# Eight instead of seven chunks in the split input projection, and another order of the work ahead of the attention jobs

### What does this kernel compute?

```python
h = rmsnorm(x, mix_norm[layer])
proj = h @ w_in[layer]                      # 1024 x 5560
(sb_q, sb_k, sb_v, n_q, n_kc, n_vc, n_ks, n_vs, n_kw, n_vw, n_g,
 m_cq, m_ckv, m_kr, gate_logits) = jnp.split(proj, split_points, axis=-1)   # gate_logits: the last 3072 columns
y_sb = stick_breaking_attention(sb_q, sb_k, sb_v) @ sb_w_o[layer]
y_nsa = native_sparse_attention(...) @ nsa_w_o[layer]      # compressed k and v, and a bias by distance
y_mla = multi_head_latent_attention(...) @ mla_w_o[layer]
g = jax.nn.sigmoid(gate_logits + b_gate[layer]).reshape(B, S, N_MIXERS, D)
merged = g[:, :, 0] * y_sb + g[:, :, 1] * y_nsa + g[:, :, 2] * y_mla
x = x + merged @ w_out[layer]

# stick breaking, per block of queries
z = jnp.einsum('bqhd,bkhd->bhqk', qb, k) * scale
log_stay = jnp.where(causal, jax.nn.log_sigmoid(-z), 0.0)
after = lax.cumsum(log_stay, axis=3, reverse=True) - log_stay
w = jnp.where(causal, jnp.exp(jax.nn.log_sigmoid(z) + after), 0.0)
# compression of keys and values
jax.nn.silu(flat @ w1) @ w2
```

### Which lines change?

Chunk 7 joins the split projection; chunk 8 takes its place as the fp32 chunk ahead of the jobs, one tile in front of the compression and one behind it; chunks 9 and 10 stay between the job steps. Ahead of the jobs the order of each engine changes: the stick scores and their Abs, Exp and Ln come first and the compression after them; VectorE sums the squares of both latent tiles ahead of the stick scores and scales the heads behind them; the first layer's bias flips move ahead of the compressed output. Stick scores, flips, stick sums get their banks from a group of four. The weights' slots are dealt in another order, and the semaphores of the value and stick outputs become those of their banks (left out here).

```diff
@@ -29,7 +29,7 @@
...
 BGATE_LO = 32
-SPLIT_CHUNKS = 7
+SPLIT_CHUNKS = 8
 IN_HALVES = 2 * SPLIT_CHUNKS
@@ -50,7 +50,7 @@
...
-LATE_UNITS = [(c, t) for c in (8, 9, 10) for t in range(NT)]
+LATE_UNITS = [(c, t) for c in (9, 10) for t in range(NT)]
 LATE_STEPS = STEPS - 1
@@ -61,7 +61,7 @@
...
-    banks = {"turn": (0, 1), "proj": (2, 3), "score": (4, 5), "outp": (6, 7), "wide": (2, 3, 4, 5)}
+    banks = {"turn": (0, 1), "proj": (2, 3), "score": (4, 5), "outp": (6, 7), "wide": (2, 3, 4, 5), "stick": (4, 5, 6, 7)}
     turns, count, plan = {kind: 0 for kind in banks}, [0] * 8, {}
@@ -84,14 +84,15 @@
...
         use("proj", [(L, w, t) for t in range(NT) for w in ("uq", "ukv")])
-        use("proj", [(L, "c1"), (L, "c1t")] + [(L, "proj", 7, t) for t in range(NT)] + [(L, "c2")])
+        use("proj", [(L, "proj", 8, 0), (L, "c1"), (L, "c1t"), (L, "proj", 8, 1), (L, "c2")])
         use("proj", [(L, "proj", *LATE_GATES[s]) for s in sorted(LATE_GATES)])
         use("proj", [(L, "y", t, h, m) for t in range(NT) for h in range(2) for m in range(3)])
-        use("score", [(L, "z", h) for h in range(4)] + [(L, "S", h) for h in range(4)])
+        use("stick", [(L, "z", h) for h in range(4)])
+        if L == 0:
+            use("stick", [(L, "flip", h) for h in range(8)])
+        use("stick", [(L, "S", h) for h in range(4)])
         use("score", [(L, "sc", i) for i in range(NT)] + [(L, "s", j, half) for j in range(len(JOBS)) for half in range(2)])
         use("wide", [(L, "out", t, h) for t in range(NT) for h in range(2)])
-        if L == 0:
-            use("outp", [(L, "flip", h) for h in range(8)])
         use("outp", [(L, "sbo", hp) for hp in range(2)] + [(L, "mlao", i, 0) for i in range(NT)])
@@ -102,13 +103,14 @@
...
     for L in range(DEPTH):
-        seq += [(L, "in", c) for c in range(SPLIT_CHUNKS)] + [(L, "small"), (L, "w1", 0), (L, "w1", 1)]
-        slots += [0, 1, 2, 0, 1, 2, 0] + [1, 2, 3]
-        seq += [(L, "in", c) for c in range(SPLIT_CHUNKS, 11)] + [(L, "wo", 0), (L, "wo", 1), (L, "wout", 0), (L, "wout", 1)]
-        slots += [0, 1, 2, 3] + [0, 1, 2, 3]
+        seq += [(L, "in", c) for c in range(SPLIT_CHUNKS)] + [(L, "small"), (L, "w1", 0), (L, "in", 8), (L, "w1", 1)]
+        s0, s1, s2 = (0, 1, 2) if L == 0 else (2, 0, 1)
+        slots += [s0, s1, s2, s0, s1, s2, s0, s1] + [s2, s0, s1, 3]
+        seq += [(L, "in", c) for c in range(9, 11)] + [(L, "wo", 0), (L, "wo", 1), (L, "wout", 0), (L, "wout", 1)]
+        slots += [s0, 3] + [s1, s2, s0, 3]
         if L == 0:
             seq += [(L, kind, g) for kind, g in DENSE_CHUNKS]
-            slots += [m % RING for m in range(len(DENSE_CHUNKS))]
+            slots += [(1, 2, 0, 3)[m % RING] for m in range(len(DENSE_CHUNKS))]
     assert len(seq) == len(slots)
...
@@ -452,7 +457,7 @@
...
                 elif kind in ("small", "w1"):
-                    bank_written(sp, (L, "c2"))
+                    bank_written(sp, (L, "c2" if kind == "small" else "c1"))
                 elif kind == "wo":
@@ -746,7 +751,7 @@
...
                     act(ngate[:, t, :], proj[:, t, NG:NG + 24], ACT.Exp, scale=-1.0).then_inc(ng_exp, 1)
-                projection_out(L, 6, 0)
+                projection_out(L, SPLIT_CHUNKS - 1, 0)
                 mixer_inputs_0(1)
@@ -761,8 +766,14 @@
...
-                    act_e.wait_ge(*((head_sums, NT * L + NT) if t == 0 else (mla_sums, NT * L + 1)))
-                    act(tmp[:, 0:768], mqk[:, t, :, :].rearrange("p h d -> p (h d)"), ACT.Square).then_inc(mla_sq, 1)
+                    act_e.wait_ge(head_sums, NT * L + NT)
+                    act(tmp[:, 768 * t:768 * t + 768], mqk[:, t, :, :].rearrange("p h d -> p (h d)"), ACT.Square).then_inc(mla_sq, 1)
+                act_e.wait_ge(stick_z, L + 1)
+                act_e.wait_ge(mla_sums, NT * L + NT)
+                link(act(stick_tmp[:, :, :], stick, ACT.Abs))
+                link(act(tmp, tmp, ACT.Exp, scale=-1.0))
+                act(tmp, tmp, ACT.Ln, bias=1.0).then_inc(stick_ln, 1)
+                projection_out(L, 8, 0)
                 key = (L, "c1")
@@ -770,13 +781,6 @@
...
                 act(ce[:, :, :], ch[:, :, :], ACT.Exp, scale=-1.0).then_inc(ch_exp, 1)
-                projection_out(L, 7, 0)
-
-                act_e.wait_ge(stick_z, L + 1)
-                act_e.wait_ge(mla_sums, NT * L + NT)
-                link(act(stick_tmp[:, :, :], stick, ACT.Abs))
-                link(act(tmp, tmp, ACT.Exp, scale=-1.0))
-                act(tmp, tmp, ACT.Ln, bias=1.0).then_inc(stick_ln, 1)
                 for t in range(NT):
@@ -789,8 +793,7 @@
...
                     key = (L, "sbo", hp)
-                    act_e.wait_ge(stick_out, 2 * L + hp + 1)
-                    nc.scalar.copy(yT[:, hp, :], ps[:, bank(key), 0:SEQ]).then_inc(bank_free[bank(key)], 1)
+                    read_out(key, yT[:, hp, :], ps[:, bank(key), 0:SEQ])
                 for s in range(STEPS):
...
@@ -1097,11 +1097,13 @@
...
+            def latent_sums(L, t):
+                dve.wait_ge(mla_sq, NT * L + t + 1)
+                V.tensor_reduce(msum[:, t, :], tmp[:, 768 * t:768 * t + 768].rearrange("p (h d) -> p h d", d=MQ), AX.X,
+                                ALU.add).then_inc(mla_sums, 1)
+
             def latent_heads(L, t):
                 m = mqk[:, t, :, :]
-                dve.wait_ge(mla_sq, NT * L + t + 1)
-                V.tensor_reduce(msum[:, t, :], tmp[:, 0:768].rearrange("p (h d) -> p h d", d=MQ), AX.X,
-                                ALU.add).then_inc(mla_sums, 1)
                 dve.wait_ge(mla_rstd, NT * L + t + 1)
@@ -1153,43 +1155,49 @@
...
                 link(V.reciprocal(flat, flat))
-                projection_out(L, 6, 1)
+                projection_out(L, SPLIT_CHUNKS - 1, 1)
                 turned_mixer_inputs(L, 1)
...
                 for t in range(NT):
-                    latent_heads(L, t)
-
-
+                    latent_sums(L, t)
                 for t in range(NT):
...
                     bank_read(dve, (L, "ukv", t))
-                def stick_scores(h):
+                for h in range(4):
                     key = (L, "z", h)
...
                                            in1=stick_mask[:, :], op0=ALU.mult, op1=ALU.add).then_inc(bank_free[bank(key)], 1)
-                stick_scores(0)
-                stick_scores(1)
+                for h in range(4):
+                    bank_read(dve, (L, "z", h))
+                link(V.tensor_copy(cmax[0:1, 0:1], ones[0:1, 0:1]))
+                dve.sem_inc(stick_z, 1)
+                for t in range(NT):
+                    latent_heads(L, t)
+                dve.wait_ge(stick_ln, L + 1)
+                V.scalar_tensor_tensor(out=stick_tmp[:, :, :], in0=stick, scalar=0.0, in1=stick_tmp[:, :, :],
+                                       op0=ALU.max, op1=ALU.add).then_inc(stick_sp, 1)
+
+                def bias_out_of(heads_):
+                    for h in heads_ if L == 0 else ():
+                        key = (0, "flip", h)
+                        bank_written(dve, key)
+                        V.tensor_copy(bias[:, h, :], ps[:, bank(key), 0:384]).then_inc(bank_free[bank(key)], 1)
...
                                 ALU.add).then_inc(ch_ready, 1)
+                bias_out_of(range(4))
                 dve.wait_ge(ch_exp, L + 1)
...
                 V.tensor_tensor(ch[:, :, :], ch[:, :, :], ce[:, :, :], ALU.mult).then_inc(ch_act, 1)
-                stick_scores(2)
-                stick_scores(3)
-                bank_read(dve, (L, "z", 2))
-                bank_read(dve, (L, "z", 3))
-                link(V.tensor_copy(cmax[0:1, 0:1], ones[0:1, 0:1]))
-                dve.sem_inc(stick_z, 1)
-                projection_out(L, 7, 1)
+                projection_out(L, 8, 1)
                 V.tensor_copy(head_rows.rearrange("p (h n) -> p h n", h=8),
@@ -1198,13 +1206,11 @@
...
                 V.tensor_reduce(ksum[0:N_CMP, :], csq[0:N_CMP, :, :], AX.X, ALU.add).then_inc(ck_sums, 1)
+                bias_out_of(range(4, 8))
                 dve.wait_ge(ck_rstd, L + 1)
...
-                dve.wait_ge(stick_ln, L + 1)
-                V.scalar_tensor_tensor(out=stick_tmp[:, :, :], in0=stick, scalar=0.0, in1=stick_tmp[:, :, :],
-                                       op0=ALU.max, op1=ALU.add).then_inc(stick_sp, 1)
                 key = (L, "kct")
@@ -1217,15 +1223,11 @@
...
                                     ALU.subtract).then_inc(bank_free[bank(key)], 1)
-                bank_read(dve, (L, "S", 2))
-                bank_read(dve, (L, "S", 3))
+                for h in range(4):
+                    bank_read(dve, (L, "S", h))
                 dve.sem_inc(stick_t, 1)
                 if L == 0:
-                    for h in range(8):
-                        key = (0, "flip", h)
-                        bank_written(dve, key)
-                        V.tensor_copy(bias[:, h, :], ps[:, bank(key), 0:384]).then_inc(bank_free[bank(key)], 1)
-                    for h in (6, 7):
```

(55 more changed lines are left out.)

### What did one profiled run look like?

How to read it: one execution, slowest core, us unless ns; L and a number is a source line. 1 busy time by engine, 2 the same in 40 slices (tenths; PEclk the granted TensorE clock), 3 DMA queues, 4 the chain that set the end, 5 groups by cost and what they waited for, 6 DMA issues and landing times.

```text
span 1761.6 us, 18800 instructions
## 1 busy us (share of the span) xinstructions
PE 1689.7 (96%) x7714; PEld 1308.3 (74%) x7714; DVE 1269.0 (72%) x1141; ACT 1002.5 (57%) x925; POOL 60.7 (3%) x88
## 2 busy tenths in 40 slices
PE   6989998999989899989999999999999999999997
PEld 5855557888878555578888888888888888888885
DVE  4555455544356354669898998998988989989886
ACT  3414434434244244337777777777777777777773
POOL 1010000000001000000000000000000000000010
PEclk9999999999989999989999999999999999999998
DMA  7525317544443272469999999999999999999991
GB/s 269 194 96 191 96 50 261 183 176 143 144 160 114 96 239 96 147 261 366 372 368 385 364 375 382 361 381 378 363 389 372 368 386 368 374 380 364 383 336 56
DMA packets 205491, 475.08 MB, mean 270 GB/s; under 512 B 7099, under 2 KB 21025, under 8 KB 205400
## 3 DMA queue, kind: packets, MB, share of 16 engines
q1 hardware_dynamic: 201620, 462.76, 72.5%
q0 software_dynamic: 2624, 9.44, 1.4%
q10 hardware_dynamic: 1156, 1.61, 0.3%
HBM read 468.01 MB, written 5.79 MB: 269 GB/s over the span
## 4 chain that ended last, share of the span: by engine, by line
PE 86%; DVE 8%; ACT 2%; issue 2%; POOL 1%; DMA 1%; DVEq 0%; SPq 0%; ACTq 0%
PE ps L2021 59%; PE ps L1657 7%; PE ps L1685 5%; PE ps L1954 3%; PE ps L1692 2%; DVE w_lo L1415 2%; PE ps L2034 2%; PE ps L1972 1%; ACT w_hi L914 1%; PE ps L1792 1%; PE ps L1778 1%; PE ps L1825 1%; DMA arena<-in_w_in_dram 1%; PE ps L1979 1%; DMA arena<-in_dense_w_gate_dram 0%
## 5 line engine op out<-in xcount | busy, mean ns | idle before, releaser
L1415 DVE TENSOR_TENSOR w_lo<-arena,w_hi 128x2048 fp32r<-128x2048 f32 (+1 forms) x366 | 828.8, 2274 | 184.0 <-ACT w_hi L914 183.2
L914 ACT CAST w_hi<-arena 128x2048 fp32r<-128x2048 f32 (+1 forms) x366 | 694.2, 1897 | 231.2 <-PE ps L2021 231.1
L2021 PE MATMUL ps<-w_hi,e_hi 128*128 128x512 f32 x896 | 356.5, 398 | 1.5 <-DVE e_lo L1499 1.5
L2021 PE MATMUL ps<-w_hi,e_lo 128*128 128x512 f32 x896 | 350.9, 392 | 0.0
L2021 PE MATMUL ps<-w_lo,e_hi 128*128 128x512 f32 x896 | 241.3, 391 | 0.0
L2021 PEld LDWEIGHTS ps<-w_lo,e_hi 128*128 128x128 f32 x896 | 168.2, 188 | 37.3
L2021 PEld LDWEIGHTS ps<-w_hi,e_hi 128*128 128x128 f32 x896 | 168.4, 188 | 36.5 <-issue 1.6
L2021 PEld LDWEIGHTS ps<-w_hi,e_lo 128*128 128x128 f32 x896 | 168.4, 188 | 35.5
L2021 PE MATMUL ps<-w_hi,a_hi 128*128 128x512 f32 x536 | 170.4, 399 | 4.4 <-DVE a_lo L1389 4.4
L2021 PE MATMUL ps<-w_hi,a_lo 128*128 128x512 f32 x536 | 167.5, 394 | 0.0
L2021 PE MATMUL ps<-w_lo,a_hi 128*128 128x512 f32 x536 | 143.7, 393 | 0.0
(11 more groups left out here) (332 smaller groups left out, 1749.2 us busy)
## 6 DMA issues: line engine op xcount, KB each, us to landing
arena<-in_moe_w_gate_dram SPq DMA_DIRECT2D x56, 2048.0 KB, 10.3
arena<-in_moe_w_up_dram SPq DMA_DIRECT2D x56, 2048.0 KB, 10.4
arena<-in_moe_w_down_dram SPq DMA_DIRECT2D x56, 2048.0 KB, 9.7
arena<-in_w_in_dram SPq DMA_DIRECT2D x20, 2048.0 KB, 9.4
arena<-in_dense_w_gate_dram SPq DMA_DIRECT2D x5, 2048.0 KB, 7.9
arena<-in_dense_w_up_dram SPq DMA_DIRECT2D x5, 2048.0 KB, 7.8
arena<-in_dense_w_down_dram SPq DMA_DIRECT2D x5, 2048.0 KB, 7.8
arena<-in_nsa_cmp_w_dram SPq DMA_DIRECT2D x4, 2048.0 KB, 8.4
```

The lines of the kernel that those rows point to most:

```text
L914: nc.scalar.copy(w_hi[q % SPLIT_BUFS][:, 0:w], src[:, w * half:w * half + w]).then_inc(hi_ready, 1)
L1415: V.tensor_tensor(w_lo[q % SPLIT_BUFS][:, 0:w], src[:, w * half:w * half + w], w_hi[q % SPLIT_BUFS][:, 0:w].bitcast(F32), ALU.subtract).th ...
L2021: ins = mm(out_, lhs, rhs, start=(opening and k == 0 and n == 0), stop=(closing and k == rows - 1 and n == len(which) - 1))
```

### How long did it take before?

| | before |
|---|---|
| time, median of 3 runs | 1761.38 us (1760.8 to 1762.37) |
| the profiled execution | 1763.5 us, span 1761.6 us |
| TensorE (PE) busy | 1689.7 us, 96% |
| VectorE (DVE) busy | 1269.0 us, 72% |
| ScalarE (ACT) busy | 1002.5 us, 57% |
| DMA | 475.08 MB, mean 270 GB/s |
| chain that ended last | PE 86%, DVE 8%, ACT 2%, issue 2%, POOL 1%, DMA 1% |
| mean granted TensorE clock | 0.983 |

### What was predicted before the run?

TensorE was taken to bound the kernel through both mixer stretches. The terms -5.4 + 7 - 11.3 + 2 gave -7.7 us, with one or two us more from small waits: 1752.5 us, range 1745 to 1759.

### What happened to the run time?

Faster: a run takes 0.96% less time than it did.

| | before | after |
|---|---|---|
| time, median of 4 runs | 1761.88 us (1760.8 to 1765.34) | 1746.22 us (1742.63 to 1746.94) |
| the profiled execution | 1763.5 us, span 1761.6 us | 1746.94 us, span 1745.2 us |
| TensorE / VectorE / ScalarE busy | 96% / 72% / 57% | 96% / 73% / 58% |
| mean granted TensorE clock | 0.983 | 0.986 |

The ratio of the times is 0.9904, 95% interval 0.9884 to 0.9923: about 17 us faster (the two medians alone differ by 15.7 us), where 8.9 us (1761.38 to 1752.5) were predicted.

What follows compares the result with a forecast made beforehand.

Steps and rivals of the forecast that it cites:

- TensorE bounds both mixer stretches: Both mixer stretches: TensorE sets the time, apart from a few short hand-overs through VectorE, GpSimd and ScalarE ahead of the jobs.
- A split chunk is 2.7 us cheaper than an fp32 chunk: Chunk 7's products: 11.0 us split against 13.7 us in fp32, so TensorE does 5.4 us less in all.
- most of that comes back as waits in the job steps: Two-tile job steps: with less filler TensorE waits 0.7 us for VectorE's scaling, five steps a layer, 7 us back.
- The waits ahead of the jobs go: Ahead of the jobs: waits for the stick-score bank (7.8 us) and compression weights (3.5 us) vanish, 11.3 us.
- about 2 us of new ones to come: Ahead of the jobs: stick weights' exponential no longer covered by first-layer flips, compressed rows turned right behind their product; 2 us.
- one or two more of small ones to go: Same stretch ahead of the jobs: other small waits shrink, one or two us more gained beyond the summed terms.
- The step that failed: Stretch ahead of the jobs: its gain counted as waits only, -11.3 + 2 us and one or two us more.

### Why the gain was nearly twice the predicted one

The main cause of the 17 us is the new order ahead of the attention jobs: with it alone, and seven split chunks, the kernel took 0.9910 of the time before (interval 0.9894 to 0.9927), against 0.9904 for the whole change. The eighth split chunk alone took 1.0020 (1.0008 to 1.0032). The order takes two kinds of waits out of TensorE's path, four waits in all, and with them the low clock that followed three of the four.

**TensorE bounds both mixer stretches: right.** It is busy for 58.7 of 61.6 us in the first layer's jobs after the change, and for 41.7 of 44.1 us in the stretch ahead of them.

**A split chunk is 2.7 us cheaper than an fp32 chunk, and most of that comes back as waits in the job steps: right in mechanism, the waits over-sized.** It was argued that the projection grows by 11.0 us a layer and that the jobs shrink by 13.7 less 3.5 us, because VectorE's last scaling ends the two-tile steps once there is less filler. Measured: the projections grew by 11.8 and 11.7 us, the jobs shrank by 12.1 and 11.3 us, and TensorE's idle time in them rose from 1.44 us to 2.97 us in the first layer, and by as much in the second. So 1.5 us a layer came back, not 3.5: about 0.3 us in each two-tile step, not 0.7. The prediction took the mean loss of filler, 1.2 us, for each such step, but in the step that it had read the products fell from 3.70 us only to 2.84 us, as the changed kernel's row shows (start us, us, engine line; TensorE then waited 0.3 us):

```profile
671.92 2.84 PE L1659 MATMUL ps<-arena,hT 128*128 128x512 f32 x6
```

With four products in each two-tile step and two in the others the idle time fell to 1.68 us a layer and the two job stretches by 2.7 us together, which shows that those waits are VectorE's pace. In sum the prediction had the chunk at -5.4 us of work and +7 us of waits, +1.6 us; in the two profiled executions the four parts that it touches add up to +0.1 us, and alone it gave no gain. That these sums are near each other is in part luck: the waits were smaller than predicted, and the projections grew by more.

**The waits ahead of the jobs go: right.** 7.8 us for the stick scores' bank and 3.5 us for the compression weights were to go, about 2 us of new ones to come, and one or two more of small ones to go. Neither wait is left. The new ones (for the stick weights' exponential, for the compression's hidden rows ahead of their turning, for the compressed keys ahead of theirs) are 0.4 to 0.9 us each. Idle time there fell by 10.9 us, from 15.2 to 4.4 us, which is what these terms give.

**The step that failed: the value of the stretch ahead of the jobs was put at the waits alone, 11.3 - 2 us and one or two more, and the time of TensorE's own products there was taken to stay as it was.** The stretch gave 17.8 us (9.5 + 8.3), about 7 us more. 10.9 us of it are idle time, and 6.9 us are TensorE's busy time, with as many products as before. What was left out is the clock. Before, the granted clock was 0.66 in the five microseconds behind the second layer's wait for the compression weights, 0.66 behind its wait for the stick scores' bank, and 0.64 and 0.68 in the two stretches of five that held and followed the 5.2 us wait in the first layer. Over the stretches it was 0.94 of 53.6 us and 0.93 of 47.6 us, which is 3.2 + 3.3 = 6.5 us of clock not granted. After, it was 1.00, and 0.98 of 39.3 us, 0.8 us. The difference, 5.7 us, is an estimate from rounded means, but the products agree with it: the fp32 tile behind the stick scores took 8.1 and 8.8 us before and 7.1 us after, in both layers, and the second layer's 64 compression products took 8.8 us in place of the 7.2 us of the first, where no low clock stood. About one more microsecond came from the bias flips of the first layer: two flips took 1.56 us in the chain before, and four took 2.60 us after. They have four banks in place of two to go round, but that this is the reason was not shown.

The other reading, that the low clock stood there by chance and had nothing to do with the waits, was tried by putting one wait of 3.9 us back into each layer of the changed kernel. The granted clock fell from 1.00 to 0.50 over the five microseconds behind it, in both layers, eight products took 9.9 and 10.1 us in place of 7.1, and the kernel took 12.0 us more (13.4 us by medians) for 7.8 us of waiting. 0.50 is the level of 1.2 GHz. The Trainium skill's page "TensorE: Matmul & The Clock Gate", section "What's actually happening", states that "the default state is throttled, and activity releases the throttle"; the trace agrees, with 0.50 behind the wait and 0.94 and 0.90 in the next five microseconds.

**What stays open.** The part behind the second layer's jobs took 1.3 us more; it did so again in the changed kernel with the wait put back (1061.0 us) and not with the order alone or the chunk alone (1059.8 us), and the cause was not followed. The projections grew by 0.7 us a layer more than the products say (by 10.7 and 10.9 us with the chunk alone). This is in part a difference between executions: up to the first layer's latent heads the changed kernel took 118.6 us, and 117.6 us in the kernel with the late products dealt out unevenly, which is the same program up to there. How much of the order's gain comes from the bank group of four and how much from the weights' slots was not measured either.

### What carries over to other kernels?

Price a wait of the engine that bounds the kernel at more than its length: look at the granted clock of the stretch behind it and at the length of equal products there and elsewhere, and add what is missing. Work moved to a cheaper form may gain nothing where it was the filler of steps that another engine paces; deal the rest of the filler by what each kind of step needs before looking for cheaper products. Independent work that stands between a producer and its reader, as the fp32 tile does here between the stick scores and the compression, can be worth more than its own saving: with TensorE held ahead of it until the scores were done, 12 us of the 17 were gone.

### What was not expected of the hardware?

A wait of 3.9 us of TensorE was followed by a granted clock of 0.50 for five microseconds, each time, and cost 6.7 and 7.0 us in place of 3.9. In the kernel before, a wait of only 2.2 us, in five microseconds of which TensorE was busy for 2.8, was followed by 0.66. A wait of 1.3 us was followed by 1.00, and so was one of 1.8 us in the kernel with the eighth split chunk alone, whose compression products took 7.2 us. Executions of one and the same kernel differ with the mean clock: the changed kernel took 1746.94 us at 0.986 and 1742.63 us at 0.991.

The clock column can miss such a stretch. In the run of the order alone, behind the wait of 3.4 us ahead of the first split products, it showed 1.00, but the products began 0.43 us apart (17.41, then 17.83 us), and 0.23 us apart later (21.92, then 22.15 us):

```profile
16.00:20.00 4.00, 3.16 (x8) 2.52 (x9) 4.00 (x5) 1.53 (x3) 0.00 (x0) 1.00 1.03 398
```

```profile
17.41 0.63 PE L1687 MATMUL ps<-in_hi,n_lo 128*128 128x512 f32 x1
17.83 0.63 PE L1687 MATMUL ps<-in_hi,w_hi 128*128 128x512 f32 x1
...
21.92 0.40 PE L1687 MATMUL ps<-in_hi,w_hi 128*128 128x512 f32 x1
22.15 0.40 PE L1687 MATMUL ps<-in_hi,n_lo 128*128 128x512 f32 x1
```

All six profiled executions have this slow stretch at that place, and it did not last equally long: the products were back at the shorter distance at 20.6 us in one and at 22.8 us in another. So the distance between equal products is the firmer sign of a low clock here.
